# Low parts of three of eight weight blocks moved from VectorE (DVE) to GpSimd (POOL) in a one-core hybrid decoder step

**Trace summary.** How to read it: one execution, slowest core, us unless ns; L and a number is a source line. 1 busy time by engine, 2 the same in 40 slices (tenths; PEclk the granted TensorE clock), 3 DMA queues, 4 the chain that set the end, 5 groups by cost and what they waited for, 6 DMA issues and landing times.

```text
span 2083.1 us, 41559 instructions
## 1 busy us (share of the span) xinstructions
PE 2050.7 (98%) x16979; PEld 2026.6 (97%) x16979; DVE 1399.3 (67%) x1681; ACT 827.9 (40%) x1177; POOL 271.6 (13%) x263
## 2 busy tenths in 40 slices
PE   7999999999999999999999999999999999999997
PEld 7999999999999999999999999999999999999997
DVE  5643435454643797777877777777776877687765
ACT  6232333234222454444444444444445444434431
POOL 1021212423566100000000000000000000000025
PEclk9999999999999999999999999999999999999999
DMA  9422222332444334343343443433337533734342
GB/s 275 143 74 81 81 81 81 98 103 57 138 128 148 120 109 142 121 142 121 126 154 105 139 139 123 137 116 131 111 114 262 174 112 92 253 115 115 89 153 83
DMA packets 301484, 264.77 MB, mean 127 GB/s; under 512 B 7182, under 2 KB 279142, under 8 KB 301192
## 3 DMA queue, kind: packets, MB, share of 16 engines
q1 hardware_dynamic: 293072, 244.74, 38.0%
q0 software_dynamic: 3168, 11.94, 1.7%
q10 hardware_dynamic: 5160, 6.88, 1.0%
HBM read 230.17 MB, written 35.45 MB: 128 GB/s over the span
## 4 chain that ended last, share of the span: by engine, by line
PE 96%; DVE 2%; DMA 1%; SPq 0%; issue 0%; ACT 0%; POOL 0%; DVEq 0%; ACTq 0%; POOLq 0%
PE pu L1039 39%; PE pu L742 23%; PE pa L1039 18%; PE pu L1118 4%; PE pa L742 4%; PE pa L1118 2%; PE pu L774 1%; PE pa L845 1%; PE pu L865 1%; PE pa L854 1%; PE pu L1211 1%; DVE a_lo L1892 0%; DMA fraw<-f_t 0%; PE pu L1020 0%; PE pa L1020 0%; DMA res<-x_prompt 0%
## 5 line engine op out<-in xcount | busy, mean ns | idle before, releaser
L1039 PE MATMUL pu<-X,w_hi 128*128 128x260 f32 x4592 | 843.2, 282 | 2.7 <-issue 1.8
L1039 PEld LDWEIGHTS pu<-X,w_hi 128*128 128x128 f32 x4592 | 716.7, 189 | 3.2 <-issue 3.0
L1039 PE MATMUL pu<-X,w_lo 128*128 128x260 f32 x2296 | 649.3, 283 | 0.0
L1039 PEld LDWEIGHTS pu<-X,w_lo 128*128 128x128 f32 x2296 | 433.1, 189 | 0.0
L1039 PE MATMUL pa<-X,w_hi 128*128 128x260 f32 x2032 | 382.3, 282 | 0.0
L1039 PEld LDWEIGHTS pa<-X,w_hi 128*128 128x128 f32 x2032 | 320.8, 188 | 0.0
L1039 PE MATMUL pa<-X,w_lo 128*128 128x260 f32 x1016 | 287.0, 282 | 0.0
L742 PE MATMUL pu<-a_hi,w_hi 128*128 128x260 f32 (+1 forms) x1248 | 257.5, 288 | 0.2 <-DVE a_lo L1892 0.2
L742 PE MATMUL pu<-a_lo,w_hi 128*128 128x260 f32 (+1 forms) x1248 | 252.8, 284 | 0.0
L742 PE MATMUL pu<-a_hi,w_lo 128*128 128x260 f32 (+1 forms) x1248 | 252.2, 284 | 0.0
L1277 ACT ACTIVATE w_hi<-w_raw 128x1024 fp32r<-128x1024 f32 x108 | 108.5, 1052 | 300.9 <-PE pu L742 140.5
(11 more groups left out here) (320 smaller groups left out, 2909.8 us busy)
## 6 DMA issues: line engine op xcount, KB each, us to landing
w_raw<-w_gate SPq DMA_DIRECT2D x44, 1024.0 KB, 5.2
raw_b<-w_up SPq DMA_DIRECT2D x42, 1024.0 KB, 5.1
w_raw<-w_in SPq DMA_DIRECT2D x72, 512.0 KB, 4.9
w_raw<-w_down SPq DMA_DIRECT2D x48, 512.0 KB, 5.2
w_raw<-w_out SPq DMA_DIRECT2D x32, 512.0 KB, 4.1
w_raw<-w_down SPq DMA_DIRECT2D x16, 1024.0 KB, 5.7
f_t<-fbuf SPq DMA_DIRECT2D x42, 260.0 KB, 2.1
t_t<-tbuf SPq DMA_DIRECT2D x16, 520.0 KB, 3.8
```

Of the source, the lines that this page charges most:

```text
L1039: last = mm(bank, wt[low][:, P * j:P * j + P], X[:, 2 * X_REGION[x] + lo, HT * j:HT * j + HT], start=start and j == 0 and i == 0, stop=j = ...
```

**Starting point.**

| what | us |
|---|---|
| median of three runs | 2084.56 |
| lowest, highest of them | 2080.38, 2084.68 |
| profiled execution, whole time | 2084.69 |
| its span, first to last instruction | 2083.1 |
| TensorE busy | 2050.7 |
| DVE busy | 1399.3 |
| ACT busy | 827.9 |
| POOL busy | 271.6 |

**Computes.**

```
hn = rms_norm(hp, norm1_g)
bg, cg, xc, q, k, v = project(hn, w_in)
hp = hp + merge_groups(bg, short_conv(cg * xc), attention(q, k, v), ..., w_out)
h2 = rms_norm(hp, norm2_g)
hp = hp + (silu(h2 @ w_gate) * (h2 @ w_up)) @ w_down
```

**Modification.** Low part 2 of unit 0 and low parts 0 and 1 of unit 1 are no longer subtracted by DVE but by POOL, in the place between the output projection and the wait for the last part. POOL waits for the block's high part and for the low part that comes before it in the count, so that `g_lo` still counts in order; DVE waits for POOL's count in two places.

```
@@ DVE @@
             plain_lo(0, 1)
             dve.wait_ge(s.res_g, 16)
             x_norm("n21")
-            plain_lo(0, 2)
             x_lo("x3")
+            dve.wait_ge(s.g_lo, 3)
             plain_lo(0, 3)
-            plain_lo(1, 0)
-            plain_lo(1, 1)
             evacuate_half(0, 1)
             evacuate_half(1, 1)
             invert_half(1)
+            dve.wait_ge(s.g_lo, 6)
             plain_lo(1, 2)
             plain_lo(1, 3)
@@ POOL @@
+            def plain_lo(u, i):
+
+                pool.wait_ge(s.g_hi, 4 * u + i + 1)
+                pool.wait_ge(s.g_lo, 4 * u + i)
+                pool.tensor_tensor(tiles8(plain_slot(u, i, 1)), block_of(w_raw, i // 2, i % 2),
+                                   tiles8(plain_slot(u, i, 0)).bitcast(F32), ALU.subtract).then_inc(s.g_lo, 1)
+
+            plain_lo(0, 2)
+            plain_lo(1, 0)
+            plain_lo(1, 1)
             pool.wait_ge(s.shift, 32)
             pool.wait_ge(s.g_done, prod_count(LAST[2], 1))
```

**Estimate beforehand.** TensorE, holding 96% of the chain, was taken as the bound: 2084.69 us + 2.6 for the second unit's later start + 1.5 for the lowered clock = 2088.8 us; range from 2082.5 less 0.5 to 2091.5 us.

**Outcome.** About level: a run takes 0.17% more time than it did.

The changed kernel takes 2088.72 us in the median of 20 runs (2086.83 to 2093.75), the kernel before 2085.24 us in the median of 20 runs taken beside them (2079.73 to 2089.39). The ratio of the runs is 1.0017 with a 95% interval of 1.0011 to 1.0024: the change costs about 3.5 us. Forecast were 2088.8 us, with the loss at the edge of 0.2%; the interval lies on both sides of that edge.

A forecast was written before the change was run, and what follows sets the result against it.

The forecast's parts named there:

- POOL's price: Time of one 128x1024 subtraction on POOL alone: 2.39 us, with bounds of 1.89 and 4.4 us.
- Turns: POOL's read and a DVE instruction with two SBUF operands exclude each other; POOL's 2.28 us replaces 1.14 us each time.
- Steps 3 and 4: First evacuation: POOL's (1, 0) and (1, 1) hold DVE's two adds to 715.65 and 718.25 us; PSUM reads are not held.
- Step 1: POOL's (0, 2) runs between the halves of x_norm("n21"), to 708.24 us; the second half ends at 709.32 instead of 707.12.
- the signs named: Profile after: POOL's three rows 2.3 to 2.5 us, held DVE instructions over 2 us, TensorE's second-unit wait 2.7 us.
- Step 5: Behind evacuate_half(1, 1)'s PSUM reads, TensorE starts the second unit at 719.1 us instead of 716.50: +2.6 us.
- Step 6: TensorE idles 2.75 us ahead of the second unit, longer than the gap where the clock fell: +1.5 us.
- Rigid behind norm_half(1): What TensorE loses or gains at the second plain unit's start arrives at the end undiminished.
- no turn was left out: Rival: POOL's subtractions and DVE take no turns; -2.15 us, 2082.5 us; chance 0.16.
- DVE did not slip in between (1, 0) and (1, 1): Rival: both evacuation adds go before POOL's (1, 1); second unit 0.5 us late, 2085.2 us; chance 0.13.
- POOL was not dearer: Rival: POOL is slower with fp32r; 2090.6 us at a price of 3.0, 2094.8 at 4.4; chance 0.14.
- the clock stays up: Rival: the clock does not fall over the 2.75 us gap ahead of the second unit; 2087.3 us; chance 0.10.

The follow-up runs named there:

- e3_memset: The changed kernel with POOL filling the three low parts with zeros instead of subtracting; ran once, no ratio, second unit starts 18.26 us from the first reciprocal.
- e3b: The changed kernel with all its waits, but POOL's three subtractions take 4 columns of 1024; ratio 0.9985 to the kernel before.
- e1: The changed kernel with only low part (0, 2) on POOL, (1, 0) and (1, 1) back on DVE; ratio 1.0002 to the kernel before.
- e4: The changed kernel with 18 additional TensorE matmuls in the idle gap ahead of the second unit; ratio 1.0010 to the kernel before.
- e2: The changed kernel with only low parts (1, 0) and (1, 1) on POOL, (0, 2) back on DVE; ratio 1.0010 to the kernel before.
- e6: The kernel before with low part (1, 1) moved behind the two evacuations on DVE, nothing on POOL; ratio 0.9999.
- e5: The changed kernel with one more 4-column POOL subtraction ahead of (0, 2); ran once, x3 product 14.59 us from the first reciprocal.
- e8: The kernel before with DVE and ACT reordered around evacuations and second reciprocal, and unit 2's bank-freeing adds and token sums ahead of sum1 and sum3; 2081.80 us, ratio 0.9983.

**Why the prediction was right.**

By its own steps:

- **POOL's price.** 2.39 us were taken, from rows with two full operands; (1, 0) and (1, 1) took 2.41 and 2.36. The fp32r output and the strided read cost nothing extra, and the lower bound, from the broadcast row, would have been wrong.
- **Turns.** Steps 3 and 4 came as written: the two adds held to 2.13 and 2.48 us, the PSUM reads free. e3_memset shows that it is not POOL's writing, e3b that it is not the waits; its reading is what is left. The Trainium skill's rule (SBUF — State Buffer, Who interferes with whom), that a GpSimd instruction which only writes does not contend with such a DVE instruction, agrees with e3_memset, where the adds kept 0.43 us.
- **Step 1 failed in its order.** POOL was to go ahead of the second half of x_norm("n21"), as in the earlier trace rows. It started 0.46 us after its release, 0.54 us into the first half, and let the second half pass; x_lo("x3") was held instead, and of the signs named, POOL's first row came at 4.08 us and not at 2.3 to 2.5. In the rows of the projection POOL had started 0.17 us into DVE's first subtraction. The sum did not notice: both instructions stand in one line ahead of the x3 product, which came 1.06 us later (1.05 predicted).
- **Step 5:** +2.54 us (2.6 predicted), of which e1 gives 1.05 to (0, 2). The idle gap ahead of it was 2.44 us and not 2.75: TensorE was busy with the two products of x3 for 5.98 us (711.13 to 717.11), not 5.75.
- **Step 6:** the clock, +1.5 us, shown by e4. The argument for it was weaker than it looked: "longer than the gap that fell". The wait of 1.98 us ahead of the x3 product left the clock up in all four profiles that have it, and behind the wait of 1.8 us in unit 2 it fell in four profiles (before, after, e2, e6) and stayed in five (e1, e3b, e3_memset, e4, e5). The gaps of 2.4 to 2.7 us all lowered it, three of three (after, e2, e5). So the length of a gap did not decide as the argument had it, and here the forecast was lucky in its reason.
- **Rigid behind norm_half(1):** 4.08 us at the reciprocal, 4.07 at unit 2, as said.
- **The level.** That the median is 2088.72 where 2088.8 was forecast says less than it seems: the runs of one kernel spread over 7 to 10 us, and the measured difference is 3.5 us (2.3 to 5.0), not 4.1.

The rivals fell with their own signs: no turn was left out, DVE did not slip in between (1, 0) and (1, 1), POOL was not dearer. The last one, that the clock stays up, is what e4 makes artificially, and there the loss at the reciprocal is 2.6 us.

**What to carry to other kernels.**

In this kernel, moving a two-operand elementwise instruction from DVE to POOL would have relieved DVE only where DVE stood idle or read PSUM; beside a line of instructions with two SBUF operands, each POOL subtraction stood in DVE's way for most of its own, longer time (2.4 us, against a step of 1.14 on DVE). Before moving work to another engine, look for an order on the same engine: here the wait was for an evacuation that stood behind a block not yet needed, and a change of order alone (e6) gave 1.13 of the 2.15 us that the move could have brought at the second unit, and the changes of order in e8 4.5 us at the end. To measure 1 to 4 us in a run that spreads over 7, count within the profile from a point that lies just ahead of the change.

**What the runs showed of the hardware.**

POOL's first subtraction in this place starts late: 0.46 us after its release behind 16.6 us of idleness (after, e1, e4) and 0.47 in e2, against 0.14 us behind a small instruction that ended 2.4 us earlier (e5). Idleness alone doesn't do it: the small instruction of e5 began 0.08 us after its release behind 12.79 us, and in the kernel before POOL began 0.08 us after DVE (the first row) behind 31.63 us:

```profile
117.44 0.18 DVE L1888 RECIPROCAL stat<-stat 128x4 f32<-128x4 f32 x1
```

```profile
117.70 1.89 POOL L2535 TENSOR_TENSOR p_pt<-p_pt,stat 128x1024 f32<-128x1024 f32 x1 [31.63 <-DVE stat L1888]
```

What makes the first one late stays open. The late start goes with the lost turn: where POOL started 0.16 to 0.23 us into a two-operand instruction of DVE (in the output projection, of which the earlier trace rows shows one place, and in e5), it went ahead of DVE's next one; where it started 0.54 to 0.55 us into one (after, e1, e4, e3b), it did not. In e3b the same place has a subtraction of 4 columns that lasts 1.90 us, since it too waits for both halves of x_norm("n21") to pass:

```profile
703.18 1.90 POOL L2646 TENSOR_TENSOR w_lo<-w_raw,w_hi 128x4 fp32r<-128x4 f32 x1 [16.62 <-DVE w_lo L2051]
```

And the granted clock behind a short gap isn't settled by the gap's length: 1.98 us left it up four times of four, 1.8 us five times of nine. What decides between them stays open; no run was made for it.
